# Transposing x beside the output product, with the norm's root multiplied in afterwards

**Profile.** The page is one execution under the profiler, slowest core; times in us unless marked ns, Lnnn a source line. Parts: engine busy times, 40 slices in busy tenths (PEclk is TensorE's granted clock), DMA queues, the critical chain, the costliest instruction groups (busy, mean ns, idle before and its releaser), DMA issues.

```text
span 3616.3 us, 43056 instructions
## 1 busy us (share of the span) xinstructions
PE 3483.7 (96%) x15930; PEld 2848.3 (79%) x15930; DVE 2356.6 (65%) x2914; ACT 1609.5 (45%) x2105; POOL 33.4 (1%) x28
## 2 busy tenths in 40 slices
PE   7999999999899999999999999999887899999998
PEld 6888888887788888888888887878634788888887
DVE  5667888887756666777776663376655564646465
ACT  5555555554344555555554343344211343434343
POOL 0000000000000000000000000000000000000000
PEclk9999999999999999999999999799988999999999
DMA  7556666666676466666667743366002466666664
GB/s 234 155 175 221 228 227 227 222 223 215 201 237 200 145 198 220 228 231 228 230 212 272 230 159 101 103 202 209 0 0 81 153 221 200 220 201 220 200 221 157
DMA packets 357811, 687.86 MB, mean 190 GB/s; under 512 B 24592, under 2 KB 28705, under 8 KB 356385
## 3 DMA queue, kind: packets, MB, share of 16 engines
q1 hardware_dynamic: 357664, 685.82, 58.4%
HBM read 683.64 MB, written 2.10 MB: 190 GB/s over the span
## 4 chain that ended last, share of the span: by engine, by line
PE 68%; issue 21%; DVE 6%; ACT 2%; DMA 2%; DVEq 1%; SPq 0%; ACTq 0%; POOL 0%; POOLq 0%
PE acc L2041 16%; PE acc L2043 16%; PE acc L2042 16%; PE acc L2320 4%; PE acc L2322 4%; PE acc L2321 4%; DVE w_lo L1219 1%; DMA w_raw<-in_w_down 1%; PE turn L2248 1%; PE acc L2551 1%; PE turn L2062 1%; DVE ada_sum L1322 1%; PE side L2054 1%; PE turn L2078 1%; DVEq L1314 1%
## 5 line engine op out<-in xcount | busy, mean ns | idle before, releaser
L1219 DVE TENSOR_TENSOR w_lo<-w_raw,w_hi 128x1024 fp32r<-128x1024 f32 x708 | 838.4, 1221 | 396.6 <-ACT w_hi L766 363.5
L766 ACT ACTIVATE w_hi<-w_raw 128x1024 fp32r<-128x1024 f32 x708 | 738.7, 1062 | 718.5 <-DMA w_raw<-in_w_up 301.9
L2041 PE MATMUL acc<-w_hi,in_h 128*128 128x512 f32 x1408 | 552.8, 393 | 0.0
L2043 PE MATMUL acc<-w_hi,in_l 128*128 128x512 f32 x1408 | 548.7, 390 | 0.0
L2042 PE MATMUL acc<-w_lo,in_h 128*128 128x512 f32 x1408 | 548.2, 389 | 0.0
L1980 DVE TENSOR_TENSOR w_lo<-w_raw,w_hi 128x1024 fp32r<-128x1024 f32 x252 | 302.7, 1222 | 204.8 <-ACT w_hi L1183 196.0
L2320 PE MATMUL acc<-w_hi,in_h 128*128 128x512 f32 (+1 forms) x1024 | 407.3, 398 | 17.3 <-issue 5.5
L1183 ACT ACTIVATE w_hi<-w_raw 128x1024 fp32r<-128x1024 f32 x252 | 264.6, 1060 | 334.8 <-DMA w_raw<-in_w_mlp 334.1
L2321 PE MATMUL acc<-w_lo,in_h 128*128 128x512 f32 (+1 forms) x1024 | 401.1, 392 | 0.0
L2322 PE MATMUL acc<-w_hi,in_l 128*128 128x512 f32 (+1 forms) x1024 | 401.0, 392 | 0.0
L1322 DVE SCALAR_TENSOR_TENSOR ada_sum<-w_raw,silu_c,ada_sum 128x512 f32<-128x512 f32 x450 | 327.5, 750 | 31.4 <-issue 7.5
(11 more groups left out here) (331 smaller groups left out, 4763.5 us busy)
## 6 DMA issues: line engine op xcount, KB each, us to landing
w_raw<-in_w_up SPq DMA_DIRECT2D x352, 512.0 KB, 3.5
w_raw<-in_w_mlp SPq DMA_DIRECT2D x256, 512.0 KB, 3.7
w_raw<-in_w_in SPq DMA_DIRECT2D x200, 512.0 KB, 3.6
w_raw<-in_w_ada SPq DMA_DIRECT2D x192, 512.0 KB, 4.1
w_raw<-in_w_down SPq DMA_DIRECT2D x176, 512.0 KB, 4.5
w_raw<-in_w_o SPq DMA_DIRECT2D x64, 512.0 KB, 3.6
w_raw<-in_w_out SPq DMA_DIRECT2D x32, 512.0 KB, 3.7
x_sb<-in_x SPq DMA_DIRECT2D x1, 2048.0 KB, 7.9
```

What stands on the lines that cost most here:

```text
L766: nc.scalar.activation(hi[s][:, ks], raw[s][:, ks], ACT.Copy).then_inc(w_hi[s][h], 1)
L1219: nc.vector.tensor_tensor(lo[s][:, ks], raw[s][:, ks], hi[s][:, ks].bitcast(F32), ALU.subtract).then_inc(w_lo[s][h], 1)
L2041: nc.tensor.matmul(acc[p][i][:], high(kt)[:, tok], hi[s][:, k], start=(kt == first), stop=False)
L2043: last = nc.tensor.matmul(acc[p][i][:], low(kt)[:, tok], hi[s][:, k], start=False, stop=(kt == final))
```

**Old kernel.**

| what | value |
|---|---|
| median of 3 runs | 3614.69 us (3610.45 to 3619.61) |
| profiled execution, its own time | 3618.04 us |
| span of the profile | 3616.3 us |
| TensorE busy | 3483.7 us, 96% of the span |
| VectorE busy | 2356.6 us, 65% |
| ScalarE busy | 1609.5 us, 45% |
| granted TensorE clock, mean | 0.976 |
| granted clock from 2808 to 2857 us | 1.00 |
| granted clock from 2857 to 2886 us | 0.82 |

**Computes.**

```python
out_l, _, _ = token_mixer(hl, s_f, s_b, grid, lp)      # ends with @ lp['w_out']
x = x + g1 * out_l
hl2 = rmsnorm(x, norm2_w[i]) * (1.0 + sc2) + sh2       # rmsnorm: x * rsqrt(mean(x*x) + eps) * w
x = x + g2 * sqrelu_mlp(hl2, w_mlp1[i], w_mlp2[i])     # square(relu(h @ w1)) @ w2
```

**Patch.** As soon as a chunk of x has been added to, TensorE transposes it with the identity, two output pieces after the chunk's last; the fourth chunk follows the last product. ScalarE scales the turned tiles by (1 + scale) times the norm's weight into `n2_f`. The diagonal of the root is multiplied by a matrix of ones, which gives the root of every token as a row on all partitions of a PSUM bank. VectorE multiplies `n2_f` by that row, pair by pair. ScalarE then adds the shift and rounds to `in_h`, and VectorE makes `in_l` from `n2_f`, the shift and `in_h`. The MLP's first four pieces wait for two pairs each, not for all eight. `part2_lo` has counted 16 before this stage.

```diff
--- before.py
+++ after.py
@@ -252,6 +252,7 @@
     g_diag = sbt("g_diag", [P, 4, P], at=at_junk2)
     hid_h = sbt("hid_h", [P, KT, TOK], F32R, at(32))
     hid_l = sbt("hid_l", [P, KT, TOK], F32R, at(48))
+    n2_f = sbt("n2_f", [P, KT, TOK], at=at(32))
     y2 = [sbt(f"y2_{i}", [P, TT, CH], at=at(88 + 4 * i)) for i in range(2)]
     res_t = [sbt(f"res_t{i}", [P, TT, CH], at=at(80 + 4 * i)) for i in range(2)]
     f_norm = sbt("f_norm", [P, D], at=at(64))
@@ -305,6 +306,7 @@
     sin_arg, sin_s, filt_s, filtered = sem("sin_arg"), sem("sin_s"), sem("filt_s"), sem("filtered")
     abs_s = sem("abs_s")
     yf_s, conv_s, gdiag_s = sem("yf_s"), sem("conv_s"), sem("gdiag_s")
+    n2_s = sem("n2_s")
     hid_hi, hid_sq, final_s = sem("hid_hi"), sem("hid_sq"), sem("final_s")
 
 
@@ -528,6 +530,7 @@
     for b in range(2):
         side_uses[b] += (["cum"], [])[b] + [("state", d) for d in range(2)] + ([("ada", ADA_BLOCK), ("ada", ADA_BLOCK + 1)], [])[b] + ["CB"] + [("off", g, i) for g in range(2) for i in range(TT)]
         side_uses[b] += [("norm", o) for o in range(2)] + [("conv", o, c) for o in range(2) for c in range(2)]
+        side_uses[b] += (["root"], [])[b]
     SIDE = [{u: k for k, u in enumerate(side_uses[b])} for b in range(2)]
 
     w_in_b, w_out_b = t["w_in_2"][0], t["w_out_2"][0]
@@ -1164,12 +1167,28 @@
             for i in range(TT):
                 square_sum2(x_sb[:, i, c * CH:(c + 1) * CH], x_parts[:, i, c:c + 1]).then_inc(x_sq, 1)
 
+        def scaled_chunk(c):
+            for u in (2 * c, 2 * c + 1):
+                b, k = UNITS["n2", u]
+                act_.wait_ge(t_full[b], k)
+                for f in range(2):
+                    kt = 2 * u + f
+                    a = nc.scalar.activation(n2_f[:, kt], tb[b][:, f * TOK:(f + 1) * TOK], ACT.Copy, scale=scale2[:, 2, kt:kt + 1])
+                a.then_inc(t_free[b], 1)
+
         for n in range(16):
             if n >= 2:
                 split_hi2(OUT0 + n + 2)
             if n in OUT_LAST:
                 x_squares2(OUT_LAST.index(n) + 1, OUT_LAST.index(n))
-        whole_hi([("n2", i) for i in range(8)], in_f, in_h, 0)
+            if n - 3 in OUT_LAST:
+                scaled_chunk(OUT_LAST.index(n - 3))
+        scaled_chunk(3)
+        for i in range(8):
+            act_.wait_ge(n2_s, i + 1)
+            for kt in (2 * i, 2 * i + 1):
+                a = nc.scalar.activation(in_h[:, kt], n2_f[:, kt], ACT.Identity, bias=mod[:, 48 + kt, 0:1])
+            a.then_inc(part2_hi, 1)
 
         def hidden(q, last):
 
@@ -1965,7 +1984,23 @@
                 gated_add(0, c % 2, c)
         x_norm(56, 21)
         diagonal(x_rstd)
-        whole([("n2", i) for i in range(8)], in_f, in_l, in_h, 2, lambda kt: mod[:, 48 + kt, 0:1], 0, 24)
+
+        def block_n2_low(i):
+            dve.wait_ge(part2_hi, 24 + i + 1)
+            for kt in (2 * i, 2 * i + 1):
+                a = nc.vector.scalar_tensor_tensor(in_l[:, kt], n2_f[:, kt], mod[:, 48 + kt, 0:1], in_h[:, kt].bitcast(F32), ALU.add, ALU.subtract)
+            a.then_inc(part2_lo, 1)
+
+        for u in (6, 7):
+            b, k = UNITS["n2", u]
+            dve.wait_ge(t_free[b], k + 1)
+        dve.wait_ge(side_full[0], SIDE[0]["root"] + 1)
+        for i in range(8):
+            two = n2_f[:, 2 * i:2 * i + 2]
+            nc.vector.tensor_tensor(two, two, side[0][:, 0:TOK].unsqueeze(1).to_broadcast([P, 2, TOK]), ALU.mult).then_inc(n2_s, 1)
+            if i > 0:
+                block_n2_low(i - 1)
+        block_n2_low(7)
 
         def hidden(q, last):
 
@@ -2344,12 +2379,6 @@
                 pe.wait_ge(side_free[b], k)
             return side[b]
 
-        def turn_normed(name, src):
-
-            for i in range(8):
-                turn2((name, i), [src[:, j, kt * P:(kt + 1) * P] for kt in (2 * i, 2 * i + 1) for j in range(TT)],
-                      [diag[:, j] for j in range(TT)])
-
         def turn_x2(u):
             pe.wait_ge(xn_ready, 2)
             turn2(("x", u), [x_n[:, j, kt * P:(kt + 1) * P] for kt in (2 * u, 2 * u + 1) for j in range(TT)])
@@ -2567,6 +2596,11 @@
             for i in range(4):
                 turn2((name, i), [src[:, j, kt * P:(kt + 1) * P] for kt in (2 * i, 2 * i + 1) for j in range(TT)])
 
+        def turn_added(c):
+            pe.wait_ge(x_up, c + 1)
+            for u in (2 * c, 2 * c + 1):
+                turn2(("n2", u), [x_sb[:, j, kt * P:(kt + 1) * P] for kt in (2 * u, 2 * u + 1) for j in range(TT)])
+
         turn_branch(0)
         for n, (c, k) in enumerate(OUT):
             if k == 2 and n < NS:
@@ -2579,9 +2613,14 @@
             if n in OUT_FIRST:
                 p = take(("out", c))
             product2(OUT0 + n, 4 * k, [(c % 2, in_h, in_l, CH)], 0, 4 * OUT[OUT_FIRST[c]][1], 4 * OUT[OUT_LAST[c]][1] + 3)
+            if n - 2 in OUT_LAST:
+                turn_added(OUT_LAST.index(n - 2))
+        turn_added(3)
+        o = fill_side(0, "root")
         pe.wait_ge(diag_s, 1)
-        turn_normed("n2", x_sb)
-        pe.wait_ge(part2_lo, 24)
+        for i in range(TT):
+            last = nc.tensor.matmul(o[:, i * P:(i + 1) * P], masks[:, ONES], diag[:, i], start=True, stop=True)
+        last.then_inc(side_full[0], 1)
 
         def hidden(q, last_q):
             aq = 4 * q if last_q else pe.snap(q * 4)
@@ -2601,6 +2640,8 @@
                 p = c % 2
                 pe.wait_ge(acc_free[p], aq + (MLP_A[p] + c // 2))
                 for s in range(NS):
+                    if c == 0:
+                        pe.wait_ge(part2_lo, 16 + 2 * s + 2)
                     product2(mlp_product(NS * c + s), 4 * s, [(p, in_h, in_l, CH)], q)
                     if s == 0 and c > 0:
                         turn_hidden(c - 1)
```

**Predicted.** TensorE, 96% busy outside the 22.2 us before the last stage, was taken as the bound. An earlier start of 7.7 us minus 1.7 of stall gives 6.0, taken as 5.7 for the low clock: 3609.0 us, range 3604 to 3614.

**After the run.** The edit hardly moved the run time (-0.24%).

The changed kernel takes 3609.01 us (median of 13 runs, 3602.64 to 3617.76); the kernel before, measured beside it, takes 3618.75 us (median of 13). The ratio is 0.9976, with a 95% interval of 0.9966 to 0.9985: 5 to 12 us faster. The profiled execution was the slowest of the 13, 3617.76 us with a span of 3616.0 us, and the kernel before has almost the same span, 3616.3 us, so the two spans don't show the gain. The changed kernel ran 7.3 us behind the trace of before already when the output product restarts after the turning of its second branch (2799.52 against 2792.18 us). Nothing that the change touches runs ahead of that point. The traces are therefore compared from that restart on.

What follows compares the result with a forecast made beforehand.

Steps and rivals of the forecast that it cites:

- the hole between the output product and the last stage: The 22.2 us between TensorE's output product and the last stage's first product; time saved there was claimed to reach the end.
- work between output products: Three groups of eight transposes between output products on TensorE, claimed to cost their full length, at most 3.0 us.
- The earlier start: The last stage's first product waits for two pairs, not eight, and was claimed to start 7.7 us earlier, at 2873.8.
- What is given back at the third product: VectorE's weights for the last stage's third product, ready near 2887.9, wanted by TensorE at 2886.2: 1.7 us of stall.
- The clock: TensorE's somewhat longer low clock after the longer idle time; it lowered the gain from 6.0 to 5.7 us.
- The way in which the kernel would have ended slower: TensorE stays at 1.2 GHz for the last stage's first two products: 9.6 us more, about 3618 us; given little chance.

**Why the prediction came out as it did.**

The forecast was 3609.0 us, 5.7 us less than before, with 90% on a change within 0.3%. The median came out at 3609.01 us. That the two figures agree this well is partly luck: the kernel before, measured over 13 runs, stands at 3618.75 us and not at the 3614.69 of its first three, so the measured gain is 9.7 us (5 to 12). The part of it that the traces place in the changed stretch, from the output product's restart after the turning of its second branch to the first addition into `y_sum`, is 6.4 us.

**The main cause.** The gain is that the last stage's first product starts after two pairs of tiles, while VectorE is still at work on the other six. With the new turning kept but the wait for all eight pairs put back, the kernel took 3614.64 us against 3616.16 before (from 7 us faster to 1 slower), and the changed stretch was 1.9 us longer than before. With only this split of the wait, put on the old kernel, the whole took 3606.72 us against 3616.16 (7 to 15 us faster), and the stretch was 5.3 us shorter; with both changes it was 6.4 us shorter. The figures of the stretch are from one trace each; an edit that moves no start changed it by 0.2 us.

**Where TensorE is the bound.** The forecast said that time won in the hole between the output product and the last stage reaches the end, and that work between output products costs its full length. The first held: of 7.4 us won at the first product 6.4 were left at the first addition. The second held nearly: three groups of eight transposes made the output product 2.71 us longer (forecast: at most 3.0), 0.9 us a group. Done after the last product they cost TensorE nothing, but ScalarE's 12 scalings then delay the norm, and the hole grew by 2.55 us.

**The earlier start.** Forecast 7.7 us, measured 7.4 (89.34 to 81.97 us after the output product's restart). A pair was forecast to cost VectorE about 1.5 us, and it cost 1.39 once the pairs followed each other. But the first two, with the way through ScalarE, took 4.2 us from VectorE's first multiply to the first product (2877.32 to 2881.49 us), not 3.7, and VectorE could start 0.7 us sooner behind the diagonal, not 0.9. The smaller cost of the transposes made up for part of it.

**What is given back at the third product.** This is the term that was mis-sized: a stall of 1.7 us was forecast, and TensorE stood still for 0.57 us (the second product's last matmul started at 2893.98 us, so the next was due 0.23 later, at 2894.21, and came at 2894.78). Both sides of a difference of two large sums were off. Counted from the output product's restart, VectorE's weight parts were forecast at 95.7 us and let TensorE go on at 95.3, while TensorE was forecast to want them at 94.0 and did at 94.7. The mechanism is right: with 24 idle transposes put into TensorE's idle time, so that the first product ran at full clock, the standstill grew from 0.57 to 1.83 us and the third product started at the same time (95.42 against 95.26 us after the restart).

**The clock.** 0.3 us were allowed for a longer time at the lower clock. Eight matmuls of the last stage ran at the spacing of the lower clock (0.43 us, at full clock 0.23) instead of seven, and the eleventh started 0.23 us later relative to the first. The way in which the kernel would have ended slower, two whole products at 1.2 GHz, did not come. Its price was also too high: 9.6 us count from full clock, while the kernel before already pays about 1.5 of them, and the stall of 1.7 would have gone. By the forecast's own terms that is 7.7 - 8.1 = -0.4 us, so about 3615 us and not 3618.

The terms now add up: 7.4 - 0.6 - 0.2 = 6.6 us, against 6.4 between the two traces.

**What stays open.** Measured as whole kernels, the changed kernel and the four others that move a start or the turning beat the one before by 2 to 6 us more than their stretch shows (changed kernel: 9.7 us for 6.4; the split wait alone: 9.4 for 5.3; all chunks turned behind the last output product: 12.4 for 6.7; the wait for all eight pairs with the new turning: 1.5 us faster for a stretch 1.9 us longer; the 24 idle transposes: 8.6 for 6.3). An edit of the same form that moves no start gave 0.3 us, with an interval of 6 us faster to 2 slower. From the first addition to the end the seven traces take 618.8 to 620.5 us (before: 620.0), so in the traces at most 1.2 us of the excess lies behind the stretch. In code ahead of it that no variant changes, they differ by up to 18 us: the restart lies between 2781.57 and 2799.52. So a difference of that size ahead of the stretch can't be read from single traces, and its cause was not found.

**What to carry to other kernels.**

When the consumer runs on the bottleneck engine, first split its wait in the order in which it reads: that gave 5.3 of the 6.4 us here with a few lines. Then look at what stands ahead of it in that engine's queue: 32 turning matmuls capped the early start, and moving them gave 1.1 us more by the traces, though by itself it lost 1.9. As whole kernels, 9.7 us with the moved turning and 9.4 without it are not told apart, so most of the edit's length bought little. Before the next saving there, find the second runner: the third product's weights were already 0.6 us late, and with them unmoved nothing more won at the first product would have come through, as the idle transposes showed.

**What the runs showed of the hardware.**

- Idle time of TensorE costs again after it: at the 1.2 GHz level (granted clock 0.50) matmuls of 512 columns start 0.43 us apart, at 2.4 GHz (1.00) 0.23. Ahead of the last stage's first product, after 3.5 us without work that followed 32 turning matmuls (the kernel before), 7 matmuls ran at the slow spacing; after 4.3 us that followed only eight transposes and the two matmuls that give the root as a row (the changed kernel), 8; after 12.3 us (the new turning with the wait for all eight pairs), 13; right behind the 32 turning matmuls (the split wait alone), none. The length of the idle time alone doesn't order them: at the output product's restart, after 3.2 us, it was 8.
- Transposes brought the full clock here. Busy times by stretch of the kernel with 24 idle transposes (length, busy of PE, PEld, DVE, ACT, POOL with counts, granted clock, DMA share, GB/s); the first three rows hold transposes, the last the first product:

```profile
2867.30:2869.00 1.70, 1.70 (x10) 1.70 (x9) 1.28 (x2) 0.65 (x2) 0.00 (x0) 0.50 0.00 0
2869.00:2870.50 1.50, 1.50 (x9) 1.50 (x9) 1.21 (x3) 1.05 (x3) 0.00 (x0) 0.50 0.00 0
2870.50:2872.20 1.70, 1.70 (x10) 1.70 (x9) 1.70 (x5) 0.92 (x3) 0.00 (x0) 0.50 0.00 0
2872.20:2875.00 2.80, 2.80 (x14) 2.35 (x13) 2.80 (x7) 1.84 (x5) 0.00 (x0) 0.98 0.00 0
```

The granted clock is 0.50 during all of them and 0.98 right behind, where without these 24 transposes 8 matmuls ran slowly first. The Trainium skill, in "TensorE: Matmul & The Clock Gate", Part 4 on PE-mode transpose, says that the full clock does not engage for transposes, since they do not count as busy time the way other work does. These float32 transposes differ from that, with only eight more transposes and those two matmuls between the output product and them, and the measurement decides.

- Turning eight 128x128 tiles between products at full clock delayed the next matmul's start by 0.79 us, and by 0.9 with its longer first spacing.
